# A two-layer decoder step on one core: weight splitting moved between evacuation and product in the embedding gates, and ScalarE making the high part of the next layer's rows

## The chip, the core and the metric

The kernel runs on one core of a Trainium2 chip. The metric is the device time of one execution in microseconds (us). The engines are TensorE (PE), VectorE (DVE), ScalarE (ACT), GpSimd (POOL) and SyncE (SP, which issues the weight transfers).

## The reference, cut to what matters

Two layers are computed for 264 tokens (256 of a prompt and 8 samples) with 1024 features. At a layer's end stands the embedding gate, which is where the change lies, and the next layer begins with a norm of its result:

```python
def hybrid_layer(h, p_i, prev_a, prev_c, g_mix, w_in, ...):
    n = rmsnorm(h, g_mix)
    z = n @ w_in
    ...
    h = h + y @ w_o
    h = h + ffn(rmsnorm(h, g_ffn))
    h = h + jax.nn.sigmoid(rmsnorm(h, g_ple) @ w_ple_gate) * (p_i @ w_ple_proj)
    return h, new_a, new_c, v
```

`rmsnorm` divides each token's row by the root of its mean square and multiplies by a gain per feature. The feed-forward part of layer 0 is dense, that of layer 1 sends each token to two of eight experts. A final rmsnorm follows layer 1.

## The kernel before

**Layout.** Features lie on the 128 partitions and tokens along the free dimension, so `h` is eight tiles of 128x264, one for each block of 128 features. A weight matrix is used as 128x128 blocks. A product of 1024 by 1024 is eight *chunks*: a chunk is one 128x264 result in a PSUM bank, summed over eight blocks.

**High and low parts.** Each fp32 operand is split in two numbers of the matmul's narrower format: a high part (a rounded copy) and a low part (operand minus high part). A block then takes three matmuls (`L627`, `L630`, `L631` in `project`), so a chunk takes 24. Weights come through `ring` in slots of 32 blocks. They are split a *quarter* (8 blocks, 128x1024) at a time: ACT writes `whi` (`high_upto`, L836), then DVE writes `wlo` (`low_upto`, L1184). Four quarters of each are held; a buffer is free again when PE has begun the quarter after the one that lay in it. In the gates a chunk uses exactly one quarter, and the splitting runs three quarters ahead of it.

**The norm's rows.** The root of a norm isn't applied to the rows. `gain` (L1190 and L1191) makes high and low part of `h` times the gain, and the chunk's result is multiplied by the reciprocal root `rstd` when it is taken out of its bank (`evacuate`, L1203). The mean square comes from ACT's squares `sq`, which PE averages with a matrix of ones (`average`, L642, two matmul records for each of eight tiles). So PE goes from layer 0 to layer 1 only after the squares of all eight tiles of the finished `h`, and ACT's root (L819) follows it.

**The embedding gate** (`"ple"` in the tables of chunks). For each of the eight chunks `k`, DVE evacuates to `up` (L1203), ACT takes the sigmoid (`sig`, L1010), DVE multiplies `pp`, the projected embedding, by it (L1488) and adds to `h` (L1490 in layer 0, L1494 in layer 1). In layer 0 DVE then makes the parts of `h` times layer 1's gain `g_mix`, `hid_hi` and `hid_lo`, and then splits a quarter of weights; in layer 1 it only splits. ACT squares tile `k - 1` behind the sigmoid of chunk `k` (L1013), and the last tile at the end (L1015).

**Order and waits.** Each engine runs its own list in program order, and waits are semaphores. Where DVE reads what its own instruction before has written, `link` makes it wait for its own semaphore. PE may run four banks ahead of the evacuations.

Of the kernel before, what the change touches and what calls it, by code (L numbers as in the profile page):

```python
# [42 lines left out]
KD = D_MODEL // P  # L43
# [82 lines left out]
def dense_quarters(chunk):  # L126

    return min(NEED[chunk] + AHEAD, DENSE_Q)


def tail_quarters(k):
    return min(k + 1 + AHEAD, TAIL_SLOTS * QUARTERS)
# [3 lines left out]
def build(nc, wstream, x_in, p_in, par_in, state_in, y_out, a_prompt, a_sample, c_prompt, c_sample, v_sample):  # L136
    xn_rows = nc.dram_tensor("xn_rows", [T, ROW], F32, kind="Internal").ap()
    y_rows = nc.dram_tensor("y_rows", [UNITS * CAP, D_MODEL], F32, kind="Internal").ap()
    with ExitStack() as ctx:
# [3 lines left out]
        def sem(name):  # L143
            return ctx.enter_context(nc.semaphore(name))
# [99 lines left out]
        def col(l, name, i=0):  # L244
            o = PAR[name][0] + i
            return par[:, l, o:o + 1]

        def cols(l, name):
# [28 lines left out]
            "mean", "centred", "squared", "variance", "root_v", "scaled", "ln_b", "vt", "vtok", "mixed",  # L277
            "y_c", "y_a", "y_b", "ys_sq", "y_ms", "y_root", "y_normed", "yn_hi", "yn", "sq_ffn",
            "gh_ple", "sq_ple", "sig_ple", "tails", "w_sT", "p_lo")} for l in range(DEPTH)]
        L[0].update({n: sem(n) for n in ("gh_ffn", "silu", "hid_f32", "hid_hi", "hid", "hid2")})  # L280
        L[1].update({n: sem(n) for n in ("y_fin_sq", "y_fin_h")})
        F = {n: sem(n) for n in ("ms_fin", "root_fin", "y_fin", "normed", "turned", "ntok", "logits",
                                 "exp_in", "exp_out", "member", "ranks", "xn_stored", "row_ids", "weights",
# [532 lines left out]
        def _(act):  # L816
# [46 lines left out]
            for l in range(DEPTH):  # L863
# [136 lines left out]
                        nc.scalar.activation(sq[:, k, :], h[:, k, :], ACT.Square).then_inc(S["sq_ple"], 1)  # L1000
                root_of(bank[4], root[:, :], (S["ms"], 3), S["root"])
                done = L[l + 1]["sq_mix"] if l + 1 < DEPTH else S["y_fin_sq"]
                made = L[l + 1]["gh_mix"] if l + 1 < DEPTH else S["y_fin_h"]
                for k in range(KD):
                    if l:
                        high_upto(tail_quarters(k), tail)
                    else:
                        high_upto(dense_quarters(B["ple"] + k))
                    act.wait_ge(acc_evac, B["ple"] + k + 1)
                    nc.scalar.activation(sig[:, k % 2, :], up[:, k % 2, :], ACT.Sigmoid).then_inc(S["sig_ple"], 1)  # L1010
                    if k:
                        act.wait_ge(made, k)
                        nc.scalar.activation(sq[:, k - 1, :], h[:, k - 1, :], ACT.Square).then_inc(done, 1)  # L1013
                act.wait_ge(made, KD)
                nc.scalar.activation(sq[:, KD - 1, :], h[:, KD - 1, :], ACT.Square).then_inc(done, 1)  # L1015
            root_of(bank[4], root[:, :], (F["ms_fin"], 1), F["root_fin"])


# [143 lines left out]
        def _(dve):  # L1162
            steps = [0]

            def link(ins):

                steps[0] += 1
                ins.then_inc(dve_step, 1)
                dve.wait_ge(dve_step, steps[0])
# [9 lines left out]
            def low_upto(n, S=dense):  # L1179

                before = 0 if S is dense else (PRE_MOE + N_EXP * UNIT_SLOTS) * QUARTERS
                for q in range(done_lo[0], n):
                    dve.wait_ge(S["hi"], q + 1)
                    nc.vector.tensor_tensor(wlo[:, q % SPLITS, :], quarter_at(before + q),  # L1184
                                            whi[:, q % SPLITS, :].bitcast(F32), ALU.subtract).then_inc(S["lo"], 1)
                done_lo[0] = max(done_lo[0], n)

            def gain(l, name, k, signal, hi=gh_hi, lo=gh_lo):

                link(nc.vector.tensor_scalar(hi[:, k, :], h[:, k, :], col(l, name, k), None, ALU.mult))  # L1190
                nc.vector.scalar_tensor_tensor(lo[:, k, :], h[:, k, :], col(l, name, k), hi[:, k, :].bitcast(F32),  # L1191
                                               ALU.mult, ALU.subtract).then_inc(signal, 1)

            def reciprocal_root(ready, dst=rstd, src=root[:, :]):
                dve.wait_ge(*ready)
                link(nc.vector.reciprocal(dst[:, :], src))  # L1196

            def evacuate(chunk, dst, scale=rstd):

                if chunk < BASE[1]["ple"]:  # L1200
                    low_upto(NEED[chunk])
                dve.wait_ge(acc_ready, chunk + 1)
                nc.vector.tensor_tensor(dst, bank[chunk % BANKS][:, 0:T], scale[:, :], ALU.mult).then_inc(acc_evac, 1)  # L1203
# [13 lines left out]
            for l in range(DEPTH):  # L1217
# [259 lines left out]
                        gain(l, "g_ple", k, S["gh_ple"])  # L1477


                reciprocal_root((S["root"], 3))  # L1480
                for k in range(KD):
                    if k >= 2:
                        dve.wait_ge(S["sig_ple"], k - 1)
                    if l:
                        low_upto(k + 1, tail)
                    evacuate(B["ple"] + k, up[:, k % 2, :])
                    dve.wait_ge(S["sig_ple"], k + 1)
                    link(nc.vector.tensor_tensor(pp[:, k, :], pp[:, k, :], sig[:, k % 2, :], ALU.mult))  # L1488
                    if l + 1 < DEPTH:
                        link(nc.vector.tensor_tensor(h[:, k, :], h[:, k, :], pp[:, k, :], ALU.add))  # L1490
                        gain(l + 1, "g_mix", k, L[l + 1]["gh_mix"], hid_hi, hid_lo)
                        low_upto(dense_quarters(B["ple"] + k))
                    else:
                        nc.vector.tensor_tensor(h[:, k, :], h[:, k, :], pp[:, k, :], ALU.add).then_inc(S["y_fin_h"], 1)  # L1494
                        low_upto(tail_quarters(k), tail)
            reciprocal_root((F["root_fin"], 1))
            dve.wait_ge(L[DEPTH - 1]["y_fin_h"], KD)
            for k in range(KD):
# [107 lines left out]
```

## Time and profile before

| | |
|---|---|
| median of 3 runs | 1157.98 us (1157.03 to 1159.18) |
| the profiled execution | 1158.55 us, of which its span is 1156.9 us |
| PE busy | 1085.7 us, 94% of the span |
| DVE busy | 941.3 us, 81% |
| ACT busy | 721.7 us, 62% |
| mean granted clock of TensorE | 0.969 |

The span runs from the first to the last recorded instruction; the 1.65 us beside it lie before and behind. A busy share is a mean over stages: the two embedding gates lie at about 341 to 374 us and 1116 to 1143 us of the span and are read on their own below. "Idle before" in a row is time in which the engine stood still ahead of that instruction, and the engine, tile and line behind the arrow ended it.

### The profile page before, as it was taken

To read this page: it belongs to the slowest core of one execution; us is meant where nothing else is said; L and a number is where in the kernel's file an instruction comes from. 1 tells how busy PE (TensorE), PEld (TensorE's weight loads), DVE (VectorE), ACT (ScalarE), POOL (GpSimd) and SP (SyncE) were. 2 spreads that over 40 slices of the span, in tenths; PEclk is the share of its full clock that TensorE was granted. 3 is DMA by queue.
4 is the path that set the end of the run, shared out by engine and by line. 5 is a ranking of instruction groups with operands and counts; after the bars stand their busy time and mean duration, and the time that the engine had idled before them with its cause. 6 is when DMAs were issued, how large, how long until landed. Compare 5 with 4: busy or idle time off the path is not lost.

```text
span 1156.9 us, 17640 instructions
## 1 busy us (share of the span) xinstructions
PE 1085.7 (94%) x6394; PEld 956.1 (83%) x6394; DVE 941.3 (81%) x1282; ACT 721.7 (62%) x880; POOL 94.8 (8%) x121
## 2 busy tenths in 40 slices
PE   6996999999998998799999999999999999999395
PEld 6995999999997997678888888888888888888265
DVE  6998866556678698768989899898998989999465
ACT  5434454434454432648888888888888888888342
POOL 5420000000000440000000010100000000010200
PEclk9998899999999999999999999999999999999768
DMA  8422345554543324227999999999999999999500
GB/s 335 180 88 75 146 156 222 201 192 154 197 160 146 143 92 147 73 107 277 378 359 403 363 391 357 380 395 342 410 357 388 372 358 402 362 396 358 216 1 38
DMA packets 24165, 292.55 MB, mean 253 GB/s; under 512 B 3128, under 2 KB 3160, under 8 KB 7216
## 3 DMA queue, kind: packets, MB, share of 16 engines
q1 hardware_dynamic: 20464, 279.24, 63.2%
q0 software_dynamic: 3648, 12.59, 2.9%
q8 instruction: 35, 0.57, 0.2%
q14 instruction: 18, 0.15, 0.0%
HBM read 284.51 MB, written 7.31 MB: 252 GB/s over the span
## 4 chain that ended last, share of the span: by engine, by line
PE 78%; DVE 16%; ACT 2%; issue 2%; DMA 1%; POOL 0%; ACTq 0%; POOLq 0%; DVEq 0%; SPq 0%
PE bank L586 15%; PE bank L590 15%; PE bank L589 15%; PE bank L627 9%; PE bank L630 9%; PE bank L631 9%; DVE wlo L1184 4%; DVE cv L1258 4%; PE bank L642 2%; DVE rstd L1196 1%; PE bank L555 1%; PE bank L539 1%; DMA ring<-y_rows,row_id 1%; PE bank L696 1%; DVE pp L1203 1%
## 5 line engine op out<-in xcount | busy, mean ns | idle before, releaser
L1113 DVE TENSOR_TENSOR wlo<-ring,whi 128x1024 fp32r<-128x1024 f32 x384 | 460.2, 1221 | 47.0 <-ACT whi L767 39.5
L767 ACT ACTIVATE whi<-ring 128x1024 fp32r<-128x1024 f32 x384 | 405.0, 1060 | 79.3 <-PE bank L586 72.4
L586 PE MATMUL bank<-whi,gh_hi 128*128 128x512 f32 x512 | 204.7, 400 | 0.0
L590 PE MATMUL bank<-whi,gh_lo 128*128 128x512 f32 x512 | 200.2, 391 | 0.0
L589 PE MATMUL bank<-wlo,gh_hi 128*128 128x512 f32 x512 | 199.5, 390 | 0.0
L836 ACT ACTIVATE whi<-ring 128x1024 fp32r<-128x1024 f32 x137 | 143.4, 1051 | 78.1 <-PE bank L627 74.8
L627 PE MATMUL bank<-hid_hi,whi 128*128 128x264 f32 x608 | 181.0, 298 | 7.9 <-ACT pp L847 4.9
L631 PE MATMUL bank<-hid_hi,wlo 128*128 128x264 f32 x608 | 175.4, 288 | 0.0
L630 PE MATMUL bank<-hid_lo,whi 128*128 128x264 f32 x608 | 175.1, 288 | 0.0
L1184 DVE TENSOR_TENSOR wlo<-ring,whi 128x1024 fp32r<-128x1024 f32 x137 | 166.3, 1224 | 0.4
L627 PE MATMUL bank<-gh_hi,whi 128*128 128x264 f32 x480 | 137.9, 287 | 1.4 <-DVE wlo L1184 1.3
L630 PE MATMUL bank<-gh_lo,whi 128*128 128x264 f32 x480 | 136.7, 285 | 0.0
L631 PE MATMUL bank<-gh_hi,wlo 128*128 128x264 f32 x480 | 136.6, 285 | 0.0
L627 PEld LDWEIGHTS bank<-hid_hi,whi 128*128 128x128 f32 x608 | 117.3, 193 | 10.6 <-ACT pp L847 5.7
L630 PEld LDWEIGHTS bank<-hid_lo,whi 128*128 128x128 f32 x608 | 117.2, 193 | 0.7
L631 PEld LDWEIGHTS bank<-hid_hi,wlo 128*128 128x128 f32 x608 | 116.7, 192 | 0.0
L586 PEld LDWEIGHTS bank<-whi,gh_hi 128*128 128x128 f32 x512 | 96.2, 188 | 22.1 <-DVE wlo L1113 3.9
L590 PEld LDWEIGHTS bank<-whi,gh_lo 128*128 128x128 f32 x512 | 96.1, 188 | 21.2
L589 PEld LDWEIGHTS bank<-wlo,gh_hi 128*128 128x128 f32 x512 | 96.3, 188 | 18.7
L586 PE MATMUL bank<-whi,hid_hi 128*128 128x512 f32 x256 | 102.6, 401 | 0.0
L590 PE MATMUL bank<-whi,hid_lo 128*128 128x512 f32 x256 | 101.0, 394 | 0.0
L589 PE MATMUL bank<-wlo,hid_hi 128*128 128x512 f32 x256 | 100.8, 394 | 0.0
(235 smaller groups left out, 1379.2 us busy)
## 6 DMA issues: line engine op xcount, KB each, us to landing
ring<-wstream SPq DMA_DIRECT2D x131, 2048.0 KB, 8.6
y_rows<-work POOLq DMA_DIRECT2D x8, 512.0 KB, 8.0
h<-x_in SPq DMA_DIRECT2D x1, 1056.0 KB, 4.9
y_out<-work POOLq DMA_DIRECT2D x2, 528.0 KB, 3.0
xn_rows<-work SPq DMA_DIRECT2D x2, 512.5 KB
par<-par_in SPq DMA_DIRECT2D x2, 494.5 KB, 7.0
c_sample<-xc POOLq DMA_DIRECT2D x2, 372.0 KB, 3.9
stc<-state_in SPq DMA_DIRECT2D x2, 360.0 KB, 9.3
```

Source lines behind the costliest of these rows:

```text
L586: mm = pe.matmul(out[:, :], xh, whi[:, pos, cols_], start=(k == 0), stop=False)
L589: pe.matmul(out[:, :], xh, wlo[:, pos, cols_], start=False, stop=False)
L590: mm = pe.matmul(out[:, :], xl, whi[:, pos, cols_], start=False, stop=(k == last))
L627: mm = pe.matmul(out, wh, hi[k], start=(k == 0), stop=False)
L630: pe.matmul(out, wh, lo[k], start=False, stop=False)
L631: mm = pe.matmul(out, wl, hi[k], start=False, stop=(k == len(hi) - 1))
L642: mm = pe.matmul(out[:, 0:T], ones[d][:, :], s, start=(k == 0), stop=(k == len(srcs) - 1))
L767: nc.scalar.activation(whi[:, q % SPLITS, :], quarter_at(q), ACT.Copy).then_inc(S["hi"], 1)
L836: nc.scalar.activation(whi[:, q % SPLITS, :], quarter_at(before + q), ACT.Copy).then_inc(S["hi"], 1)
L1113: v.tensor_tensor(wlo[:, q % SPLITS, :], quarter_at(q), whi[:, q % SPLITS, :].bitcast(F32), ALU.subtract).then_inc(S["lo"], 1)
L1184: nc.vector.tensor_tensor(wlo[:, q % SPLITS, :], quarter_at(before + q), whi[:, q % SPLITS, :].bitcast(F32), ALU.subtract).then_inc(S["lo" ...
L1258: last[c] = tick(nc.vector.scalar_tensor_tensor(dst, src, wc[:, c, k:k + 1], dst, ALU.mult, ALU.add))
```

## The change

Two things are done in the gates.

1. In both layers DVE's weight splitting (`low_upto`) is moved from the end of a chunk's work to a place right behind its evacuation, ahead of the product with the sigmoid.
2. In layer 0 ACT makes `hid_hi` (a copy of `h` with the gain as its scale) instead of DVE. The new function `next_rows(k)` does that and the square. DVE makes `hid_lo` one chunk later, in the new function `mix_low(k)`, behind the next evacuation, and waits there for ACT. A new semaphore `h_ple` tells ACT that a tile of `h` is done, where before `gh_mix` told it, which DVE raises with `hid_lo`. The addition to `h` has no wait of DVE for itself behind it any more.

```diff
@@ ScalarE
+                made = S["y_fin_h" if l else "h_ple"]
+                def next_rows(k):
+                    act.wait_ge(made, k + 1)
+                    if l + 1 < DEPTH:
+                        nc.scalar.activation(hid_hi[:, k, :], h[:, k, :], ACT.Copy, scale=col(l + 1, "g_mix", k)).then_inc(
+                            S["hid_hi"], 1)
+                    nc.scalar.activation(sq[:, k, :], h[:, k, :], ACT.Square).then_inc(done, 1)
                 for k in range(KD):
                     ...
                     act.wait_ge(acc_evac, B["ple"] + k + 1)
                     nc.scalar.activation(sig[:, k % 2, :], up[:, k % 2, :], ACT.Sigmoid).then_inc(S["sig_ple"], 1)
                     if k:
-                        act.wait_ge(made, k)
-                        nc.scalar.activation(sq[:, k - 1, :], h[:, k - 1, :], ACT.Square).then_inc(done, 1)
-                act.wait_ge(made, KD)
-                nc.scalar.activation(sq[:, KD - 1, :], h[:, KD - 1, :], ACT.Square).then_inc(done, 1)
+                        next_rows(k - 1)
+                next_rows(KD - 1)
@@ VectorE
+                def mix_low(k):
+                    dve.wait_ge(S["hid_hi"], KF + k + 1)
+                    nc.vector.scalar_tensor_tensor(hid_lo[:, k, :], h[:, k, :], col(l + 1, "g_mix", k),
+                                                   hid_hi[:, k, :].bitcast(F32), ALU.mult, ALU.subtract).then_inc(
+                                                       L[l + 1]["gh_mix"], 1)
                     evacuate(B["ple"] + k, up[:, k % 2, :])
+                    if l:
+                        low_upto(tail_quarters(k), tail)
+                    else:
+                        if k:
+                            mix_low(k - 1)
+                        low_upto(dense_quarters(B["ple"] + k))
                     dve.wait_ge(S["sig_ple"], k + 1)
                     link(nc.vector.tensor_tensor(pp[:, k, :], pp[:, k, :], sig[:, k % 2, :], ALU.mult))
-                    if l + 1 < DEPTH:
-                        link(nc.vector.tensor_tensor(h[:, k, :], h[:, k, :], pp[:, k, :], ALU.add))
-                        gain(l + 1, "g_mix", k, L[l + 1]["gh_mix"], hid_hi, hid_lo)
-                        low_upto(dense_quarters(B["ple"] + k))
-                    else:
-                        nc.vector.tensor_tensor(h[:, k, :], h[:, k, :], pp[:, k, :], ALU.add).then_inc(S["y_fin_h"], 1)
-                        low_upto(tail_quarters(k), tail)
+                    nc.vector.tensor_tensor(h[:, k, :], h[:, k, :], pp[:, k, :], ALU.add).then_inc(
+                        S["y_fin_h" if l else "h_ple"], 1)
+                if l == 0:
+                    mix_low(KD - 1)
```

On DVE, at the start of layer 0's gate (the reciprocal root and the first two chunks), these rows stood before:

```order
L1196 RECIPROCAL rstd<-root 128x264
L1203 TENSOR_TENSOR up<-bank3,rstd 128x264
L1488 TENSOR_TENSOR pp<-pp,sig 128x264
L1490 TENSOR_TENSOR h<-h,pp 128x264
L1190 TENSOR_SCALAR hid_hi<-h,par 128x264
L1191 SCALAR_TENSOR_TENSOR hid_lo<-h,par,hid_hi 128x264
L1184 TENSOR_TENSOR wlo<-ring,whi 128x1024
L1203 TENSOR_TENSOR up<-bank0,rstd 128x264
```

and these stand there now (line numbers of the changed kernel: L1209 is `evacuate`, L1190 the weight splitting, L1488 `mix_low`, L1506 the product, L1507 the addition):

```order
L1202 RECIPROCAL rstd<-root 128x264
L1209 TENSOR_TENSOR up<-bank3,rstd 128x264
L1190 TENSOR_TENSOR wlo<-ring,whi 128x1024
L1506 TENSOR_TENSOR pp<-pp,sig 128x264
L1507 TENSOR_TENSOR h<-h,pp 128x264
L1209 TENSOR_TENSOR up<-bank0,rstd 128x264
L1488 SCALAR_TENSOR_TENSOR hid_lo<-h,par,hid_hi 128x264
L1190 TENSOR_TENSOR wlo<-ring,whi 128x1024
```

The high part has left DVE, the low part of chunk 0 stands behind the evacuation of chunk 1, and the splitting stands ahead of the product.

On ACT, at the end of layer 0's gate, these rows stood before (the last sigmoid, the last two squares, the root of layer 1's first norm):

```order
L836 ACTIVATE whi<-ring 128x1024
L1010 ACTIVATE sig<-up 128x264
L1013 ACTIVATE sq<-h 128x264
L1015 ACTIVATE sq<-h 128x264
L819 ACT_TABLE_LOAD
L819 ACTIVATE root<-bank,eps 128x264
```

and these stand there now:

```order
L836 ACTIVATE whi<-ring 128x1024
L1018 ACTIVATE sig<-up 128x264
L1008 ACTIVATE hid_hi<-h,par 128x264
L1010 ACTIVATE sq<-h 128x264
L1008 ACTIVATE hid_hi<-h,par 128x264
L1010 ACTIVATE sq<-h 128x264
L819 ACT_TABLE_LOAD
L819 ACTIVATE root<-bank,eps 128x264
```

A high part stands ahead of each square, the last one too, and behind the sigmoid of the chunk that follows. There is no new table load.

## Rows read from the trace of the kernel before

**Rows 1.** The page: the span, and the busy time of TensorE.

```profile
span 1156.9 us, 17640 instructions
PE 1085.7 (94%) x6394; PEld 956.1 (83%) x6394; DVE 941.3 (81%) x1282; ACT 721.7 (62%) x880; POOL 94.8 (8%) x121
```

**Rows 2.** Busy time by stretch; behind the five engines granted clock, DMA share, GB/s.

```profile
341.00:366.00 25.00, 23.59 (x190) 22.98 (x189) 19.77 (x36) 12.53 (x20) 0.00 (x0) 1.00 0.23 85
...
372.00:378.80 6.80, 5.79 (x21) 4.85 (x22) 6.28 (x11) 3.33 (x5) 3.20 (x5) 0.51 0.29 125
...
1115.50:1119.30 3.80, 3.80 (x17) 3.59 (x17) 1.80 (x1) 3.54 (x4) 0.00 (x0) 0.50 0.00 0
1119.30:1141.00 21.70, 21.70 (x180) 21.70 (x180) 14.47 (x26) 8.67 (x17) 0.00 (x0) 1.00 0.01 2
480.00:1080.00 600.00, 599.01 (x2853) 491.21 (x2852) 534.51 (x570) 478.62 (x532) 22.95 (x16) 1.00 0.91 354
```

**Rows 3.** Timeline of DVE, layer 0's gate: start, duration, line, idle before.

```profile
344.45 0.43 DVE L1203 TENSOR_TENSOR up<-bank,rstd 128x264 f32<-128x264 f32 x1 [0.65 <-PE bank L631]
...
348.25 0.42 DVE L1203 TENSOR_TENSOR up<-bank,rstd 128x264 f32<-128x264 f32 x1
349.16 0.43 DVE L1488 TENSOR_TENSOR pp<-pp,sig 128x264 f32<-128x264 f32 x1 [0.49 <-ACT sig L1010]
349.63 0.43 DVE L1490 TENSOR_TENSOR h<-h,pp 128x264 f32<-128x264 f32 x1
350.10 0.36 DVE L1190 TENSOR_SCALAR hid_hi<-h,par 128x264 fp32r<-128x264 f32 x1
350.49 0.49 DVE L1191 SCALAR_TENSOR_TENSOR hid_lo<-h,par,hid_hi 128x264 fp32r<-128x264 f32 x1
350.90 1.22 DVE L1184 TENSOR_TENSOR wlo<-ring,whi 128x1024 fp32r<-128x1024 f32 x1
352.04 0.42 DVE L1203 TENSOR_TENSOR up<-bank,rstd 128x264 f32<-128x264 f32 x1
...
371.00 0.43 DVE L1203 TENSOR_TENSOR up<-bank,rstd 128x264 f32<-128x264 f32 x1
...
380.03 0.43 DVE L1203 TENSOR_TENSOR pp<-bank,rstd 128x264 f32<-128x264 f32 x1 [1.57 <-PE bank L631]
```

**Rows 4.** Timeline of ACT in the same gate.

```profile
348.71 0.42 ACT L1010 ACTIVATE sig<-up 128x264 f32<-128x264 f32 x1 [2.42 <-DVE up L1203]
349.04 0.41 ACT L1013 ACTIVATE sq<-h 128x264 f32<-128x264 f32 x1
349.35 1.05 ACT L836 ACTIVATE whi<-ring 128x1024 fp32r<-128x1024 f32 x1
...
373.78 0.42 ACT L1015 ACTIVATE sq<-h 128x264 f32<-128x264 f32 x1 [1.57 <-DVE hid_lo L1191]
```

**Rows 5.** Timeline of PE in the same gate and behind it.

```profile
363.65 0.36 PE L627 MATMUL bank<-gh_hi,whi 128*128 128x264 f32 x1 [0.65 <-DVE wlo L1184]
...
366.64 2.83 PE L642 MATMUL bank<-sq,ones 128*128 128x264 f32 x12
...
374.25 1.25 PE L642 MATMUL bank<-sq,ones 128*128 128x264 f32 x2 [0.75 <-ACT sq L1015]
```

**Rows 6.** Timeline of DVE, layer 1's gate.

```profile
1122.19 0.43 DVE L1494 TENSOR_TENSOR h<-h,pp 128x264 f32<-128x264 f32 x1
1122.55 1.22 DVE L1184 TENSOR_TENSOR wlo<-ring,whi 128x1024 fp32r<-128x1024 f32 x1
1123.68 0.43 DVE L1203 TENSOR_TENSOR up<-bank,rstd 128x264 f32<-128x264 f32 x1
...
1138.20 0.43 DVE L1203 TENSOR_TENSOR up<-bank,rstd 128x264 f32<-128x264 f32 x1 [1.07 <-PE bank L631]
```

**Rows 7.** Groups of ACT by form: count, busy us, mean ns, idle before.

```profile
L963 ACT ACTIVATE hid_hi<-work 128x264 fp32r<-128x264 f32 x22 | 9.4, 426 | 42.3 <-DVE work L1444 42.3
...
L819 ACT ACTIVATE root<-bank,eps 128x264 f32<-128x264 f32 x13 | 6.3, 482 | 18.2 <-PE bank L642 18.0
L847 ACT ACTIVATE pp<-bank 128x264 f32<-128x264 f32 x16 | 6.2, 390 | 14.5 <-DVE work L1203 12.9 <-ACT pp L847 0.4 <-PE bank L631 0.3
```

More of the change, by code:

```diff
@@ L279, in build @@
             "gh_ple", "sq_ple", "sig_ple", "tails", "w_sT", "p_lo")} for l in range(DEPTH)]
-        L[0].update({n: sem(n) for n in ("gh_ffn", "silu", "hid_f32", "hid_hi", "hid", "hid2")})
+        L[0].update({n: sem(n) for n in ("gh_ffn", "silu", "hid_f32", "hid_hi", "hid", "hid2", "h_ple")})
         L[1].update({n: sem(n) for n in ("y_fin_sq", "y_fin_h")})
@@ L1002, in _ @@
                 done = L[l + 1]["sq_mix"] if l + 1 < DEPTH else S["y_fin_sq"]
-                made = L[l + 1]["gh_mix"] if l + 1 < DEPTH else S["y_fin_h"]
+                made = S["y_fin_h" if l else "h_ple"]
[5 more added lines that the diff above has]
+                    nc.scalar.activation(sq[:, k, :], h[:, k, :], ACT.Square).then_inc(done, 1)
                 for k in range(KD):
```

## The prediction

> **What bounds the kernel now.** I read the page first: PE is busy 94% of the span [rows 1]. Then the stretches. In the experts' 600 us PE works 599 at full clock, and nothing of the change lies there. In layer 1's gate PE is busy the whole 21.7 us with 180 matmuls, so 0.1206 us each and 2.90 us for a chunk of 24. In layer 0's gate it is busy 23.6 of 25 us, and no engine fills the stretch [rows 2]. So the two gates have different limits, and I went on to the timelines.
>
> In layer 0 DVE's evacuations stand 3.79 us apart (348.25 to 352.04), all in one unbroken chain: evacuation to product 0.91 (0.49 of it idle, waiting for the sigmoid), product to addition 0.47, addition to high part 0.47, high to low part 0.39, low part to weight splitting 0.41, splitting to the next evacuation 1.14 [rows 3]. That is slower than PE's 2.90, so DVE with ACT's sigmoid in it sets the pace from the second chunk to the last, and PE itself waits for `wlo` once more at 363.65 [rows 5]. What the gate hands to layer 1 is the last square: ACT makes it at 373.78, released by `hid_lo` [rows 4], and PE's last averages start 0.47 later, at 374.25 [rows 5]. Everything after that hangs on PE: the first evacuation of layer 1 stands idle 1.57 us for it [rows 3]. So the gate's price is the start of that last square.
>
> In layer 1 the evacuations already wait for PE (1.07 us at 1138.20) [rows 6].
>
> **Layer 1.** There the addition, the splitting and the next evacuation lie at 1122.19, 1122.55 and 1123.68 [rows 6]. The moved splitting makes DVE's cycle shorter: evacuation to splitting 0.36 (as addition to splitting, two instructions with no wait between), splitting 1.14, product to addition 0.47, addition to evacuation 0.36, together 2.33 instead of 0.91 + 0.47 + 0.36 + 1.14 = 2.88. Both are under PE's 2.90, which never pauses in the stretch [rows 2], so the 0.55 us turn into more idle time of DVE. The last three chunks have no splitting at all, so the path from the last evacuation to the end is the same. Cover for the zero: PE's 180 matmuls. Were PE not the limit, the most it could give is five chunks of 0.55, 2.8 us. I take 0.
>
> **Layer 0, first cycle.** DVE now evacuates chunk 0 (344.45) and splits at once; the quarter's high part was written earlier on ACT. Its next evacuation could start after 0.36 + 1.14 + 0.47 + 0.36 = 2.33 us, but the bank is PE's: chunk 1 is 2.90 behind, so 347.35 in place of 348.25. **Gain 0.90 us.**
>
> **Layer 0, the six cycles to the last evacuation.** By DVE's own instructions a cycle would be 0.36 (evacuation to low part) + 0.41 + 1.14 + 0.47 + 0.36 = 2.74 us. But DVE has a new wait: the low part of chunk k - 1 needs ACT's high part, and ACT's list has it *behind the sigmoid of chunk k*, which needs the evacuation that DVE has only just done. So the wait for the sigmoid isn't gone; a longer one takes its place, with the splitting, the product and the addition queued behind it.
> - Evacuation to sigmoid on ACT: 348.25 to 348.71, 0.46 [rows 3, 4].
> - Sigmoid to the next ACT instruction: 348.71 to 349.04, 0.33 [rows 4]. So the high part starts 0.79 after the evacuation.
> - The high part itself: no such instruction is in the trace. A plain copy of this shape takes 0.426; it now reads its scale from a column of `par`. The nearest rows for such an operand are the root, which reads its bias from a column and takes 482 ns, and a plain copy from the same memory, 390 ns: 0.09 more [rows 7]. Bounds: 0.43 (column for nothing) and 0.61 (twice that excess). I take 0.52.
> - High part's end to DVE: 0.03, as between the sigmoid's end at 349.13 and the product at 349.16 [rows 3, 4]. So the low part starts 0.79 + 0.52 + 0.03 = 1.34 after the evacuation, 0.98 later than if DVE were free.
> - Then low part to splitting 0.41, splitting to product 1.14 (sigmoid long done), product to addition 0.47, addition to evacuation 0.36 (no wait any more) [rows 3, 6].
>
> Sum 3.72 us, against 3.79: **gain 0.07 a cycle, 0.42 in six**. The last evacuation comes at 347.35 + 6 x 3.72 = 369.67 instead of 371.00, 1.33 us sooner. ACT's own list (sigmoid 0.33, high part 0.42, square 0.31, weight copy 1.05) is 2.1 us of 3.72 and holds nobody else.
>
> The pace rests on one more row. The addition has 0.47 to the next instruction where DVE waits for itself (349.63 to 350.10) and 0.36 where it doesn't (1122.19 to 1122.55) [rows 3, 6]. The Trainium skill ("VectorE: DVE Perf Modes", "The DRAIN you can't avoid") says that a semaphore behind each Vector instruction costs nothing extra. These rows disagree, and go ahead of it; by the page the cycle would be 3.83.
>
> **Layer 0, the end.** Before, the last evacuation was followed by product, addition, high part, low part, and the square 2.78 us behind it (371.00 to 373.78) [rows 3, 4]. Now:
> - low part of chunk 6 at 1.34, splitting at 1.75, product at 2.89, addition at 3.36. The splitting used to lie behind the last tile's parts and is now ahead of its product: that is 1.14 us put on the path.
> - high part of chunk 7 on ACT 0.47 behind the addition's start (as evacuation to sigmoid, 0.46, with rounding): 3.83.
> - square behind it: 0.33 and the 0.09 of the column: 4.25.
>
> So 4.25 instead of 2.78: **loss 1.47 us**. The rest costs nothing. DVE's last low part starts 3.83 + 0.52 + 0.03 = 4.38 behind the evacuation, and DVE is free for layer 1 0.41 later, at 369.67 + 4.79 = 374.46. Before, it was free one whole cycle behind its last evacuation, at 371.00 + 3.79 = 374.79, so it is 0.3 us sooner even without the 1.57 us of idle time that cover it ahead of layer 1's first evacuation [rows 3]. PE wants that low part only in its eighth block, seven blocks of three matmuls behind its start: 2.5 us at 0.12 each.
>
> **The sum.** -0.90 - 0.42 + 1.47 = +0.15 us: the last square at 373.9. Span 1156.9 becomes 1157.0, and with the 1.65 us around it 1158.7. The profiled execution lies 0.57 above the median of the three runs; put on the median it is 1158.1 us. With the column free the cycle is 3.63 and the square 0.18 sooner, -0.7 us in all; with the column at twice its price +0.9. Behind the gate all waits are relative, PE works on as before, so I carry that shift to the end unchanged. 0.2% of the time is 2.3 us, about what a measurement of this kernel can tell from no change.
>
> **Rivals.**
> 1. *ACT's high part isn't waited for.* Then DVE's 2.74 lies under PE's 2.90 and the last evacuation comes at 347.35 + 6 x 2.90 = 364.75, 6.25 sooner; the end still costs its 1.47: 1153.2 us. For it: ACT is idle over 2 us of each cycle [rows 4]. Against it: that idle lies ahead of the sigmoid, the high part behind it, and program order is fixed. Chance 0.05.
> 2. *The cycle doesn't get shorter at all.* The additions keep 0.47: 3.83 a cycle, six of them 0.24 longer than before, end 0.1 longer: -0.90 + 0.24 + 1.47 = +0.8, 1158.8 us. The rule named above is this one. For it: the evacuation behind the addition isn't the pair that the 0.36 comes from. Against: 0.36 shows with other pairs of different tiles. Chance 0.12.
> 3. *The clock of TensorE comes back later; slower than before.* The clock is at half (1.2 GHz) in 372 to 378.8, behind a stretch in which PE waits for squares, and at full (2.4 GHz) in the gate up to 366 [rows 2, 5]. A matmul takes 3.80 / 17 = 0.22 us at half and 0.12 at full [rows 2], so each that is left at half costs 0.10. Now PE is done with the gate about 2.3 us sooner, as `wlo` no longer holds it, and waits more for squares. If the low clock held for 24 more matmuls, one chunk, it would cost 2.4 us: 1160.5. It decides from 23 more on. Against: what counts is when PE works again, and that moves by 0.15 us; the low stretch begins sooner, where only averages lie. Chance 0.07.
>
> My forecast has the rest, 0.76.
>
> **The numbers.** Forecast and rival 2 together (0.88) span 1157.3 to 1159.0, and the runs before scatter by 1 us to each side. Rival 3 reaches 1160.5. I take 1156.4 to 1160.2. Faster by over 0.2%: rival 1 and a little scatter, 0.07. Slower: rival 3 and a little scatter, 0.09. The same: 0.84.
>
> **What would show it.** In the new trace: evacuations in layer 0's gate 3.7 us apart, with DVE idle 0.9 to 1.0 ahead of the low part, released by ACT's `hid_hi`, and no idle ahead of the product; `hid_hi` 0.52 long; 4.25 from the last evacuation to the last square; layer 1's evacuations still 2.90 apart. It would be wrong if the wait ahead of the low part were short, if the end didn't lose what the start gains, or if the full clock came back at a clearly different distance from the last averages than the 4.5 us of before.

## The result and the profile after

| | kernel before | changed kernel |
|---|---|---|
| median of 21 runs each | 1157.03 us (1154.93 to 1159.19) | 1159.31 us (1155.81 to 1160.99) |
| ratio, 95% interval | | 1.0020 (1.0014 to 1.0026) |
| span of the profiled execution | 1156.9 us | 1158.7 us |

The time lies in the range of the prediction (1156.4 to 1160.2) and at the edge of "within 0.2%". The shift fits less well: I had worked out +0.15 us, and it is +2.3. So there are two questions: did the gate do what I said, and where do the other 2 us come from?

The page of the changed kernel:

```profile
PE 1083.4 (93%) x6394; PEld 953.3 (82%) x6394; DVE 936.0 (81%) x1274; ACT 723.6 (62%) x888; POOL 94.3 (8%) x121
```

Beside small shifts in busy time the page shows only eight instructions that moved from DVE to ACT, so I went to the timelines. First DVE in layer 0's gate: the first two evacuations, one whole cycle, and the last evacuation with what follows it (start, duration, engine, line, operation, idle before and its releaser). These rows answer to [rows 3].

```profile
342.91 0.43 DVE L1209 TENSOR_TENSOR up<-bank,rstd 128x264 f32<-128x264 f32 x1 [0.65 <-PE bank L631]
...
345.74 0.43 DVE L1209 TENSOR_TENSOR up<-bank,rstd 128x264 f32<-128x264 f32 x1 [0.45 <-PE bank L631]
...
349.42 0.43 DVE L1209 TENSOR_TENSOR up<-bank,rstd 128x264 f32<-128x264 f32 x1
350.75 0.50 DVE L1488 SCALAR_TENSOR_TENSOR hid_lo<-h,par,hid_hi 128x264 fp32r<-128x264 f32 x1 [0.90 <-ACT hid_hi L1008]
351.16 1.22 DVE L1190 TENSOR_TENSOR wlo<-ring,whi 128x1024 fp32r<-128x1024 f32 x1
352.30 0.43 DVE L1506 TENSOR_TENSOR pp<-pp,sig 128x264 f32<-128x264 f32 x1
352.76 0.43 DVE L1507 TENSOR_TENSOR h<-h,pp 128x264 f32<-128x264 f32 x1
353.11 0.42 DVE L1209 TENSOR_TENSOR up<-bank,rstd 128x264 f32<-128x264 f32 x1
...
367.83 0.42 DVE L1209 TENSOR_TENSOR up<-bank,rstd 128x264 f32<-128x264 f32 x1
...
377.86 0.43 DVE L1209 TENSOR_TENSOR pp<-bank,rstd 128x264 f32<-128x264 f32 x1 [1.66 <-PE bank L631]
```

And ACT in the same cycle and at the gate's end, which answers to [rows 4]:

```profile
349.88 0.42 ACT L1018 ACTIVATE sig<-up 128x264 f32<-128x264 f32 x1 [1.58 <-DVE up L1209]
350.21 0.50 ACT L1008 ACTIVATE hid_hi<-h,par 128x264 fp32r<-128x264 f32 x1
350.62 0.41 ACT L1010 ACTIVATE sq<-h 128x264 f32<-128x264 f32 x1
...
371.63 0.51 ACT L1008 ACTIVATE hid_hi<-h,par 128x264 fp32r<-128x264 f32 x1 [2.20 <-DVE h L1507]
372.05 0.41 ACT L1010 ACTIVATE sq<-h 128x264 f32<-128x264 f32 x1
```

The predicted wait is there: DVE stands still 0.90 us for ACT's `hid_hi`, which stands behind the sigmoid, and the wait for the sigmoid itself is gone. The cycle is 353.11 - 349.42 = 3.69 us (3.68 as the mean of five). From first to last evacuation it is 24.92 us (26.55 before), and the last square comes 4.22 behind (2.78 before). So the gate takes 29.14 in place of 29.33 us: 0.19 less.

In layer 1's gate, PE fills the stretch and DVE's evacuation waits for it, as in [rows 6]. From the first to the last evacuation it is 20.31 us (1122.64 to 1142.95) where it was 20.30: the moved splitting is worth nothing there.

(Columns: window, length, busy us and count of PE, PEld, DVE, ACT and POOL, granted clock, DMA share, GB/s.)

```profile
1121.00:1143.00 22.00, 22.00 (x183) 21.97 (x182) 14.79 (x28) 9.52 (x18) 0.00 (x0) 1.00 0.01 1
```

The lost time must be elsewhere, so I laid the two executions side by side at points that both have:

| stretch | before | after | difference |
|---|---|---|---|
| start to first evacuation of gate 0 | 344.45 | 342.91 | -1.54 |
| to the first evacuation of layer 1 | 35.58 | 34.95 | -0.63 |
| to the experts' result rows (L756), without the idle time just before them | 700.70 | 703.29 | +2.59 |
| idle time ahead of L756 | 1.44 | 3.68 | +2.24 |
| to the last evacuation of gate 1 | 58.93 | 58.12 | -0.81 |
| to the end of the span | 15.8 | 15.8 | 0.0 |

Several of these rows move by a microsecond or two. Both programs were profiled a second time (e1 and e2 below), and there the six differences are -0.90, -0.05, +1.39, +2.53, -1.08 and 0.0. So the other rows don't differ by chance alone either, but they nearly cancel: without the row of the idle time they sum to -0.4 us in the first pair and to -0.6 in the second. That row is left with the whole loss, and it is a wait with a place. ACT's row before and after:

```profile
1082.17 1.27 ACT L756 ACTIVATE work<-bank,row_scale 128x512 f32<-128x512 f32 x2 [1.44 <-issue]
```

```profile
1084.83 1.27 ACT L756 ACTIVATE work<-bank,row_scale 128x512 f32<-128x512 f32 x2 [3.68 <-issue]
```

"Issue" means that no semaphore of the profile released it. L756 is in `result_rows`, which runs here behind the branch at L986 (`with act.If(some < 1): last_rows(...)`) that follows the experts. The chain of waits lets one see the very gap (ACTq is ACT's sequencer), before and after:

```profile
1082.02 0.04 ACTq L986
...
1082.10 0.02 ACTq L755
1082.12 0.05 issue
1082.17 0.04 ACT work L756
```

```profile
1082.43 0.04 ACTq L986
...
1082.52 0.02 ACTq L755
1082.53 2.29 issue
1084.83 0.04 ACT work L756
```

ACT passes the branch and the wait at L755 at nearly the same time in both, and then stands 2.29 us instead of 0.05. The instructions in this part of the program are the same. What differs is that ACT's program has eight instructions more ahead of this point. ACT's next work, on the gathered rows (L995), is released by a DMA that depends on these result rows, so it came later too (1098.50 instead of 1096.05).

### The profile page after: what moved, and what is told of

Read it like the earlier page. It is cut to its first block, busy times and chain, and to the rows that moved or that the text cites. A ratio compares the mean times of both kernels' runs of the same rounds, so it can differ in the third digit from the quotient of the medians.

```text
span 1158.7 us, 17640 instructions
## 1 busy us (share of the span) xinstructions
PE 1083.4 (93%) x6394; PEld 953.3 (82%) x6394; DVE 936.0 (81%) x1274; ACT 723.6 (62%) x888; POOL 94.3 (8%) x121
## 4 chain that ended last, share of the span: by engine, by line
PE 77%; DVE 15%; DMA 2%; ACT 2%; issue 2%; POOL 0%; ACTq 0%; POOLq 0%; DVEq 0%; SPq 0%
PE bank L586 15%; PE bank L590 15%; PE bank L589 15%; PE bank L627 9%; PE bank L630 9%; PE bank L631 9%; DVE wlo L1190 4%; DVE cv L1264 4%; PE bank L642 2%; DVE rstd L1202 1%; PE bank L555 1%; DMA ring<-wstream 1%; PE bank L539 1%; DMA ring<-y_rows,row_id 1%; PE bank L696 1%
## 5 line engine op out<-in xcount | busy, mean ns | idle before, releaser
L1190 DVE TENSOR_TENSOR wlo<-ring,whi 128x1024 fp32r<-128x1024 f32 x137 | 166.2, 1224 | 0.4
```

## The experiments

**The theories.** A: *code position.* ACT's eight more instructions shift its code so that the fetch of a block of instructions falls just behind the branch, and this costs 2.24 us; the gate itself does what was predicted. B: *the gate.* The change in the gate (another moment at which layer 1 starts, and with it another course of TensorE's clock) costs the 2 us, and the gap is a chance of one execution. C: *the prediction was right and the difference is scatter.*

### Controls: both kernels once more

Eight bare no-operations at the start of ACT's list in the kernel before, and 120 in the changed one, six in each of 20 steps of the dense feed-forward:

```diff
# e1, kernel before
+            for _ in range(8):
+                act.nop()
# e2, changed kernel
+                            if n < 20:
+                                for _ in range(6):
+                                    act.nop()
```

> The kernel before, with eight empty instructions at the very start of ScalarE's list, where it waits for the input anyway; nothing else moves. Theory A (code blocks): the changed kernel is slower because its eight added ScalarE instructions shift ScalarE's code, so that an 8 KB block of instructions ends just behind the branch that follows the experts, and ScalarE stands still about 2.2 us there while a block is fetched. Then this kernel has the same stall: 2.2 to 2.4 us more before the first result rows of that branch (3.7 idle instead of 1.4), time longer by 2.0 to 2.5 us (ratio 1.0018 to 1.0022), with the gates as in the kernel before (29.3 us from the first evacuation of layer 0's gate to its last square). Theory B (the new order of work costs it, in the gates or by what the gates trigger later, TensorE's clock or the transfers): no stall here, time within 0.5 us of the kernel before.

> The changed kernel, with 120 empty instructions on ScalarE in layer 0's feed-forward part (six in each of twenty steps in which it waits 1.9 us anyway), so that its code behind that point lies as far from an 8 KB block's end (128 instructions of 64 bytes) as in the kernel before. Theory A: the stall of 2.2 us behind the experts is gone, layer 0's gate stays at 29.1 us, and the time is 0.2 to 0.6 us below the kernel before (ratio 0.9995 to 0.9999). Theory B: still 2 us above it.

A no-operation without a semaphore is not in the program that runs: both pages still count 17640 instructions. So these two say nothing about A, and are the two kernels over again. e1: 1157.83 against 1156.77 us, ratio 1.0005 (0.9996 to 1.0014). (A ratio is not that of the two medians beside it, and can differ from it by some 0.0005.) e2: 1159.67, ratio 1.0021 (1.0013 to 1.0030); the gap is there again, 3.97 us ahead of L756 (e1: 1.44). That is what they are worth: the 0.2% is not scatter, C falls, and the gap isn't a chance of one execution.

### Code position alone, without the change

The same eight at the same place, now raising a semaphore that nobody waits for. The gates are those of the kernel before.

```diff
+        spare = sem("spare")
...
+            for _ in range(8):
+                act.nop().then_inc(spare, 1)
             act.wait_ge(consts, len(ones) + 13)
```

> The kernel before, now with eight instructions that are surely in the program at the start of ScalarE's list: each raises a spare semaphore that nobody reads. (The bare empty instructions of the two earlier runs never reached the program: their ScalarE counts, 1543 and 1551, are those of the kernels that they were made from, so those runs repeat the kernel before and the changed kernel.) Theory A (code blocks): a stall of 2.2 to 2.5 us on ScalarE behind the experts' branch, as in the changed kernel, and the time 2.0 to 2.5 us above the kernel before (ratio 1.0018 to 1.0022). Theory B (the new order of work causes it): no stall, ratio 1.000.

The page has 17648 instructions, and the time is 1160.3 against 1157.02 us: ratio 1.0029 (1.0017 to 1.0041). The gap is there, as the row of ACT and the end of its chain show (the lines are one further):

```profile
1084.90 1.26 ACT L757 ACTIVATE work<-bank,row_scale 128x512 f32<-128x512 f32 x2 [3.68 <-issue]
```

```profile
1082.61 2.29 issue
1084.90 0.04 ACT work L757
```

The gate is that of before, 26.56 and 2.77 us. So eight instructions that do nothing make the kernel slower by 0.29%, where the change made it slower by 0.20%. B can't do that. Of the 3.3 us between the medians the gap is 2.24; the other 1.0 is within the interval, which is 1.4 us to each side. A slower stretch of layer 1, which this kernel also has, may be in it (it is described under e7).

### Code position moved on, with the change

The changed kernel with 120 such instructions in the feed-forward of layer 0, where ACT has time:

```diff
+                            if n < 20:
+                                for _ in range(6):
+                                    act.nop().then_inc(spare, 1)
                             act.wait_ge(S["hid_f32"], n + 1)
```

> The changed kernel with 120 such instructions in layer 0's feed-forward part, six in each of twenty steps in which ScalarE waits 1.9 us anyway, so that behind them ScalarE's code is shifted by 128 instructions of 64 bytes, one 8 KB block, against the kernel before. Theory A: no stall behind the experts (1.4 idle ahead of the last result rows, not 3.7 to 4.0), layer 0's gate as in the changed kernel (24.9 + 4.2 us), time 0 to 0.6 us below the kernel before, so 2.3 us below the changed kernel. Theory B: 2 us above the kernel before.

The gate is that of the change (24.93 and 4.22 us), the gap is gone, and the time is 1157.5 against 1157.02 us: ratio 1.0006 (0.9997 to 1.0015).

```profile
1081.73 1.27 ACT L757 ACTIVATE work<-bank,row_scale 128x512 f32<-128x512 f32 x2 [1.42 <-issue]
```

The forecast of +0.15 us (1.0001) lies in that interval. With e5 this crosses the two factors: the gap follows the instruction count and not the change. All twelve profiles agree: in the four whose ACT program has eight instructions more than before (the changed kernel, e2, e4, e5) the idle time is 3.68 to 3.97 us, and in the eight that have none or 128 more (before, e1, e3, e6 to e10) it is 1.42 to 1.44. With the gap, the changed kernel was 2.3 and 2.9 us above before (the first result and e2, by medians), without it 0.5; the difference of 1.8 to 2.4 us fits the 2.24 of the row.

### The splitting alone

Only part 1 of the change: the splitting behind the evacuation, `gain` and the waits as before.

```diff
                     evacuate(B["ple"] + k, up[:, k % 2, :])
+                    low_upto(tail_quarters(k), tail) if l else low_upto(dense_quarters(B["ple"] + k))
                     dve.wait_ge(S["sig_ple"], k + 1)
...
-                        low_upto(dense_quarters(B["ple"] + k))
...
-                        low_upto(tail_quarters(k), tail)
```

> One part of the change alone: the weight splitting stands between evacuation and product, and VectorE still makes the high parts. From the rows a cycle of layer 0's gate is 0.36 + 1.14 + 0.47 + 0.47 + 0.39 + 0.41 = 3.24 us instead of 3.79, seven of them, and the last square comes 3.36 behind the last evacuation instead of 2.78: 26.0 us instead of 29.3, so 3.3 us less. ScalarE's list is as long as before, so theory A expects no stall behind the experts and 3.3 us less in all (1153.8, ratio 0.9972). Theory B: whatever follows the new order costs 2.4 us of it, so 1 us less.

It is 1152.53 against 1156.77 us: ratio 0.9962 (0.9949 to 0.9975). DVE's cycle, in which no instruction waits for another engine:

```profile
347.05 0.43 DVE L1203 TENSOR_TENSOR up<-bank,rstd 128x264 f32<-128x264 f32 x1
347.39 1.22 DVE L1184 TENSOR_TENSOR wlo<-ring,whi 128x1024 fp32r<-128x1024 f32 x1
348.52 0.43 DVE L1489 TENSOR_TENSOR pp<-pp,sig 128x264 f32<-128x264 f32 x1
348.99 0.43 DVE L1491 TENSOR_TENSOR h<-h,pp 128x264 f32<-128x264 f32 x1
349.45 0.36 DVE L1190 TENSOR_SCALAR hid_hi<-h,par 128x264 fp32r<-128x264 f32 x1
...
350.26 0.43 DVE L1203 TENSOR_TENSOR up<-bank,rstd 128x264 f32<-128x264 f32 x1
```

3.21 us a cycle, 22.47 from first to last evacuation, 3.32 to the last square: 25.79, which is 3.5 us better than before. The splitting covers the sigmoid, the 0.49 us that DVE used to wait. The expected time was 3.3 us less with the stall of theory A absent, and the gap is absent (1.44 us idle ahead of L756). Part 2, the high part on ACT, gives most of this back. It takes 0.51 us out of DVE's cycle (0.40 of the high part, 0.11 of the addition's wait for itself). But the low part behind the evacuation starts 0.99 us later than the splitting does here (349.42 to 350.75 in the change, 347.05 to 347.39 here), 0.90 of it idle. The difference is the step from 3.21 to 3.69.

### The high part on ACT alone

Part 2 alone, with the splitting at the end of the cycle. (Its 120 no-operations are again the ones that aren't in the program.)

```diff
                     evacuate(B["ple"] + k, up[:, k % 2, :])
-                    if l:
-                        low_upto(tail_quarters(k), tail)
-                    else:
-                        if k:
-                            mix_low(k - 1)
-                        low_upto(dense_quarters(B["ple"] + k))
+                    if k and l == 0:
+                        mix_low(k - 1)
...
+                    low_upto(tail_quarters(k), tail) if l else low_upto(dense_quarters(B["ple"] + k))
```

> The other part alone: ScalarE makes the high part and the low part waits for it, the splitting stands at the end of a chunk as before; with the 120 empty instructions, so that theory A expects no stall. The cycle of layer 0's gate should be the 3.68 us of the changed kernel (the low part's wait sets it, wherever the splitting stands), and the last square comes 3.1 behind the last evacuation, as the splitting is not ahead of the product: 2.9 + 6 x 3.68 + 3.1 = 28.1 us instead of 29.3. Time about 1.2 us less (ratio 0.999) by theory A, 1 us more by theory B.

1157.5 against 1156.77 us: ratio 1.0011 (1.0003 to 1.0020), with the gap in it (3.93 us idle ahead of L756). The cycle is that of the change, for which the order of splitting and product doesn't count once DVE waits for `hid_hi`:

```profile
349.83 0.43 DVE L1212 TENSOR_TENSOR up<-bank,rstd 128x264 f32<-128x264 f32 x1
351.16 0.50 DVE L1491 SCALAR_TENSOR_TENSOR hid_lo<-h,par,hid_hi 128x264 fp32r<-128x264 f32 x1 [0.90 <-ACT hid_hi L1011]
...
353.52 0.43 DVE L1212 TENSOR_TENSOR up<-bank,rstd 128x264 f32<-128x264 f32 x1
```

24.98 and 3.08 us, together 28.06: 1.1 less than the change, as the last splitting isn't on the path to the last square. Against the kernel before the gate is 1.27 us shorter and the gap 2.49 longer, so 1.2 us more by both; the medians say 0.7. My expectation by theory A had left the gap out, since I took the no-operations to be in the program.

### The last splitting behind the last square

e6 with the last chunk's splitting behind its low part. This takes back the term of 1.14 us that I had put on the gate's end.

```diff
-                        low_upto(dense_quarters(B["ple"] + k))
+                        if k < KD - 1:
+                            low_upto(dense_quarters(B["ple"] + k))
...
                     mix_low(KD - 1)
+                    low_upto(dense_quarters(B["ple"] + KD - 1))
```

> As the run before it, and in layer 0's last chunk the splitting stands behind the last tile's low part again, not ahead of its product. My term for that place was 1.14 us of the 1.47 lost at the gate's end: the last square should come 4.21 - 1.14 = 3.07 behind the last evacuation, and the time be 1.1 us below the run before it. A theory by which that splitting was hidden there expects no difference.

The last square stands 3.08 us behind the last evacuation, 1.14 less than in e6; the term is exact. The median fell by more: 1154.92 us, ratio 0.9987 (0.9978 to 0.9996), which is 2.6 below e6. The rest of it lies between layer 1's first evacuation and the row scales at about 515 us: 137.33 us here, 138.89 in e6. The windows there differ in TensorE's granted clock. The kernel before, e6 and e7, in a stretch of layer 1 (columns as above):

```profile
464.00:517.00 53.00, 46.72 (x312) 39.26 (x312) 36.11 (x72) 29.54 (x49) 1.10 (x2) 0.97 0.22 80
```

```profile
464.00:517.00 53.00, 47.50 (x313) 40.07 (x312) 35.28 (x78) 28.54 (x48) 1.10 (x2) 0.94 0.22 80
```

```profile
464.00:517.00 53.00, 46.59 (x321) 39.43 (x320) 35.86 (x88) 28.45 (x48) 1.10 (x2) 0.97 0.24 88
```

PE is at half clock for longer in e6. The same two groups show in the other profiles. The way from the first evacuation to the row scales takes 138.89 to 138.97 us in the changed kernel, e2, e5 and e6, with a clock of 0.94 in that window, and 137.14 to 137.33 in the kernel before, e1, e3, e4 and e7, with 0.97. The window before it (423 to 464) has 0.92 in both groups, in e6 as in e7, so the clock there isn't what costs.

This 1.7 us is most of the +2.59 row of the table above. It doesn't take the change of the gate, since e5 has the gates of before and has it; but e6 and e7 differ only in the gate's last chunk, and one has it and the other not. It isn't mere chance either as far as the profiles go, since each of the two programs profiled twice came out the same both times. The mean clock of whole executions points the same way: 0.9723 in 22 of the kernel before, 0.9695 in 6 of e5, 0.9699 in 11 of e6, 0.9712 in 11 of e7. Single executions overlap, though: in e7 the five at 0.973 take 1153.5 to 1154.9 us, the four at 0.970 or less 1156.1 to 1157.5. What makes the stretch slower stays open. It doesn't add up to a loss of the change, as the table shows: the rows beside it take it back.

### The splitting ahead, and the last square early

Part 1 alone but for the last chunk; the squares wait for `h_ple`, which the addition raises, instead of `hid_lo`.

```diff
-                made = L[l + 1]["gh_mix"] if l + 1 < DEPTH else S["y_fin_h"]
+                made = S["y_fin_h" if l else "h_ple"]
...
+                    elif k < KD - 1:
+                        low_upto(dense_quarters(B["ple"] + k))
...
+                        nc.vector.tensor_tensor(h[:, k, :], h[:, k, :], pp[:, k, :], ALU.add).then_inc(S["h_ple"], 1)
+                        dve.wait_ge(S["h_ple"], k + 1)
```

> A version put together from what the rows say: the splitting ahead of the product in all chunks of layer 0 but the last, VectorE makes high and low part as before, and ScalarE's square waits for the addition to h alone and no longer for the low part. The cycle should be the 3.21 us that the run with the moved splitting alone showed, the last square 0.91 + 0.47 + 0.47 = 1.85 behind the last evacuation instead of 3.32. ScalarE's list is as long as in the kernel before, so no stall. Gate 22.5 + 1.85 = 24.3 instead of 29.3 us: 5 us less than the kernel before (ratio 0.9957), 1.5 less than with the moved splitting alone.

1151.19 against 1157.02 us: ratio 0.9952 (0.9939 to 0.9966). The gate is 22.46 and 1.85 us, so 5.0 of the 5.8 us between the medians are the gate's. The last square is now released by `h` itself, before the high and the low part are made.

### The splitting ahead of the low part

In the change DVE waits 0.90 us for `hid_hi` while the splitting, 1.14 us that waits for nothing, stands behind it. Here the two are swapped (e6 otherwise).

```diff
+                        low_upto(dense_quarters(B["ple"] + k))
                         if k:
                             mix_low(k - 1)
-                        low_upto(dense_quarters(B["ple"] + k))
```

> The changed kernel with the 120 instructions of the run without the stall, and one more edit: in layer 0 the splitting stands ahead of the low part that waits for ScalarE, not behind it. By my reading the cycle of 3.68 us is set by that wait (0.90 us idle) because nothing stands ahead of it. The splitting takes 1.14 us and the high part is ready 1.32 behind the evacuation, so behind the splitting (0.36 + 1.14 = 1.50) it is there: the cycle would be 0.36 + 1.14 + 0.41 + 0.47 + 0.36 = 2.74 us of VectorE, below TensorE's 2.90, and the last evacuation come 7 x 2.90 = 20.3 behind the first instead of 24.9; the last square 3.3 behind it instead of 4.2. So 5.5 us less than the run with the instructions alone (ratio 0.996 against the kernel before). A rival by which the cycle is ScalarE's (its weight copies come late) or the added order costs elsewhere expects 24 us or more.

1150.25 against 1157.85 us: ratio 0.9934 (0.9920 to 0.9947). From first to last evacuation it is 20.30 us, seven times 2.90: PE's own pace, as in layer 1. The last square comes 3.24 behind, so the gate is 23.54 us, 5.6 less than the change's 29.14, and the forecast was 5.5. The rival that expected 24 us or more from first to last evacuation falls.

### That, and a short end

e9, and in the last chunk neither splitting nor low part ahead of the product, and the last square ahead of the last high part.

```diff
                     act.wait_ge(made, k + 1)
+                    if k == KD - 1:
+                        nc.scalar.activation(sq[:, k, :], h[:, k, :], ACT.Square).then_inc(done, 1)
...
-                        low_upto(dense_quarters(B["ple"] + k))
-                        if k:
+                        if k < KD - 1:
+                            low_upto(dense_quarters(B["ple"] + k))
+                        if 0 < k < KD - 1:
                             mix_low(k - 1)
...
+                    mix_low(KD - 2)
                     mix_low(KD - 1)
+                    low_upto(dense_quarters(B["ple"] + KD - 1))
```

> As the run before it, with the end of layer 0's gate cut short: in the last chunk neither the splitting nor the low part of chunk 6 stands ahead of the product, and ScalarE squares the last tile of h before it makes its high part. The last square should come 0.91 + 0.47 + 0.47 = 1.85 behind the last evacuation: 20.3 + 1.85 = 22.2 us for the gate against 29.3 in the kernel before, 7 us less (ratio 0.994), 1.4 us less than the run before it.

1148.43 against 1157.85 us: ratio 0.9921 (0.9907 to 0.9935), the best version, 9.4 us below before. A cycle and the end on DVE:

```profile
354.88 0.43 DVE L1216 TENSOR_TENSOR up<-bank,rstd 128x264 f32<-128x264 f32 x1
355.23 1.22 DVE L1197 TENSOR_TENSOR wlo<-ring,whi 128x1024 fp32r<-128x1024 f32 x1
356.36 0.49 DVE L1495 SCALAR_TENSOR_TENSOR hid_lo<-h,par,hid_hi 128x264 fp32r<-128x264 f32 x1
...
357.78 0.43 DVE L1216 TENSOR_TENSOR up<-bank,rstd 128x264 f32<-128x264 f32 x1
...
363.58 0.43 DVE L1216 TENSOR_TENSOR up<-bank,rstd 128x264 f32<-128x264 f32 x1
```

and the last square on ACT:

```profile
365.44 0.42 ACT L1012 ACTIVATE sq<-h 128x264 f32<-128x264 f32 x1 [0.25 <-DVE h L1515]
```

20.30 and 1.86 us, so 7.2 of the 9.4 us are the gate's.

About 1 us of the rest lies right behind the gate, where TensorE's clock doesn't fall any more. In e8, e9 and e10 it stays at full (2.4 GHz); in the other nine profiles it goes to half (1.2 GHz) there. This is e10 from the gate's end on:

```profile
366.60:379.00 12.40, 12.16 (x98) 11.92 (x98) 9.34 (x15) 7.19 (x8) 10.27 (x12) 1.00 0.10 18
```

What PE did before differs: in e10 it makes the sixteen averages without a pause, in e9 and e8 it stands still 0.7 and 1.2 us for squares among them, in e3 2.7, in the kernel before 3.6 and in the changed one 5.2. From the last square to the third evacuation of layer 1 it is 11.50 us in e10 (11.03 in e8, 10.77 in e9), and 12.72 and 12.21 in the two profiles of the kernel before. The remaining microsecond isn't accounted for.

## Why the prediction came out as it did

The gate did what I had worked out, term by term. What I had carried behind it did not hold, and that the time still fell in the range is luck: the range reached up to 1160.2 for the sake of rival 3, which isn't what happened.

- **Layer 1, 0.** Right: PE is busy in all of the 22 us, the evacuations wait for it, 20.31 us from first to last (20.30 before).
- **First cycle, -0.90.** Right: 2.83 us (342.91 to 345.74) where 2.90 was put and 3.80 was.
- **The new wait and the cycle.** Right in mechanism and size. Predicted: low part 1.34 behind the evacuation, `hid_hi` 0.52 long, cycle 3.72. Measured: 1.33, 0.50, 3.68 (349.42 to 367.83 in five).
- **The end, +1.47.** Right: 4.22 where 4.25 was predicted. e7 took its 1.14 us back to the digit.
- **Sum in the gate.** +0.15 predicted, -0.19 measured: 0.07 in the first cycle, 0.2 in six others, 0.03 at the end. Two sums beside it were off: with the column free the total is -0.6 us, not -0.7 (0.15 - 0.54 - 0.18), and rival 2 left out its own 0.1 at the end (+0.9, not +0.8). Neither changes a conclusion.
- **"Behind the gate all waits are relative, PE works on as before, so I carry that shift to the end unchanged."** This is the step that failed. PE's waits are relative, but ACT's program had grown by eight instructions, and 700 us later, behind a branch, that cost 2.24 us on the path that sets the end. I had counted ACT's instructions by the time they take in the gate and found room for them; I hadn't asked where they put the code behind them. Without this term the changed kernel lies 0.5 us above before by the medians (e6) against my 0.15; my 1158.1 was put on a median of before that lay 0.95 above the later one. "PE works on as before" failed too, with less weight: the full clock came back sooner behind the gate (0.44 us gained up to layer 1's first evacuation, 5.81 behind the last square where it was 6.25), and a stretch of layer 1 took 1.7 us longer, for a reason that stays open.
- **Rival 1** (no wait for `hid_hi`): fell; the wait is 0.90 us. e9 shows that its time was to be had, by the order of two calls.
- **Rival 2** (the addition keeps 0.47): fell. Addition to evacuation is 0.35 us (352.76 to 353.11), and 0.46 with the wait for itself in e3 (348.99 to 349.45). The Trainium skill ("VectorE: DVE Perf Modes", "The DRAIN you can't avoid") says that a semaphore behind each instruction costs nothing extra. For one that is only raised these rows agree: the addition of the change raises `h_ple`, and the next instruction starts 0.35 us behind it. For a wait on DVE's own semaphore they don't: it costs 0.11.
- **Rival 3** (the clock comes back later) fell: the full clock returned 3.5 us behind the start of the last averages (372.5 to 376.0), not 4.5 as before, so sooner and not later. It is one of the signs of being wrong that I had named, and it showed on the fast side (the window's columns as above):

```profile
372.60:376.00 3.40, 3.40 (x14) 3.19 (x15) 3.33 (x7) 2.58 (x3) 2.14 (x3) 0.50 0.00 0
376.00:376.40 0.40, 0.40 (x5) 0.40 (x5) 0.20 (x1) 0.00 (x0) 0.40 (x2) 0.97 0.00 0
```

It is the only rival that would make the kernel slower by as much, and it had the size but not the cause: the time was lost by another mechanism. This clock also moves between executions by itself. The kernel before and e1, one program, have 0.57 and 0.79 in the stretch 371 to 379, and layer 1's first evacuation comes 6.25 and 5.74 us behind the last square. So the 0.44 us above may be such a draw as well.

```profile
371.00:379.00 8.00, 5.99 (x22) 5.05 (x23) 6.79 (x13) 3.87 (x6) 3.40 (x6) 0.57 0.38 162
```

```profile
371.00:379.00 8.00, 5.82 (x29) 5.29 (x30) 6.44 (x12) 3.87 (x6) 4.19 (x6) 0.79 0.34 145
```

## What to carry to other kernels

When work moves from one engine to another, follow what the receiving engine's list puts ahead of it: here the high part stood behind a sigmoid that depended on the evacuation just done, and the engine that was to be relieved waited longer than it was relieved. Put work that waits for nothing directly ahead of such a wait, not behind it (e9: a gate 5.6 us shorter than the change's), and keep the last chunk's work that nobody wants off the path to the handover (e10). If a kernel with branches changes by 2 us without a place in the changed code, look for idle time that ends in "issue" just behind a branch, and shift the code by some instructions that do nothing before blaming the change.

## What the hardware showed that I had not expected

Eight instructions more on ACT made a gap of 2.24 us behind a branch 700 us later (e5), and 120 more removed it (e6). The gap varied a little: 3.68 us idle in the changed kernel and e5, 3.97 in e2, which is the changed kernel's program again, 3.93 in e4, and 1.42 to 1.44 in all without it. The Trainium skill ("Runtime: NRT & Kernel Launch", "Instruction fetch mechanics") says that an engine streams its instructions in blocks, fetched in sequence, and that a taken branch whose target isn't in the window held forces a fetch before execution goes on. These runs agree with that in place and sign. That the gap is such a fetch is an inference: the trace has a queue for instructions,

```profile
q14 instruction: 18, 0.15, 0.0%
```

with packets of 0.15 MB / 18, so about 8 KB each. The view doesn't say which engine a packet is for, but the four kernels with 120 instructions more on ACT (e6, e7, e9, e10) have 19 of them, and all others have 18: so this queue carries ACT's instructions, alone or among others. Around the branch there are packets with and without the gap. How many instructions a block of ACT holds wasn't measured; shifts by 8 and by 120 to 128 can't tell.
